# S5 input weights of eight blocks made in the last pair of heads, one round behind its turned states, and loaded by the S5 loop

## The chip, the cores and the metric

The kernel runs on the 8 cores of one Trainium2 chip. Every core runs the same program on its own window of 192 tokens and on the context tokens that this window needs, without talking to the others. The metric is the device time of the slowest core in microseconds (us). PE is TensorE, DVE is VectorE, ACT is ScalarE, POOL is GpSimd, and SP is SyncE, which here only issues DMAs.

## The reference

One layer of a bidirectional hybrid: a gated DeltaNet branch (8 heads, both directions) and an S5 branch (64 groups of 64 complex states and 16 channels, both directions) read the same normalised input, are merged by gates, and a SwiGLU mixer follows. What the change touches is the S5 branch's input matrix:

```
a_bar = jnp.exp(lam * dt)
b_bar = ((a_bar - 1.0) / lam)[..., None] * lax.complex(b_re, b_im)
bu = lax.complex(einsum('blgp,gnp->blgn', u, real(b_bar)),
                 einsum('blgp,gnp->blgn', u, imag(b_bar)))
hs = associative_scan over tokens of  a_bar * h + bu          # both directions
y  = einsum(real(hs), c_re) - einsum(imag(hs), c_im)
```

The kernel scans in steps of 8 tokens, so the input weights of a block are `b_bar` times the powers 0 to 7 of `a_bar`: 8 (direction, group) pairs x 8 powers x 16 channels on 128 state rows (real and imaginary parts), 1024 numbers a row.

## The kernel before

The program is a sequence of phases with a barrier of all engines between two of them: the input phase, the heads, S5, and the tail. Order on every engine is written out by hand; engines meet at semaphores, and each engine and each DMA queue works strictly in its program order.

**Heads.** `phase_heads` takes the 8 heads in 4 pairs (`g` = 0 to 3). Behind the preparation of a pair come 9 rounds (`ROUNDS`), 7 over context slots and 2 over the window. A round goes: PE multiplies the state with keys (L1223), DVE makes the right-hand side `rhs` (L1578), PE solves (L1239), ACT copies `u` (L1406), PE makes the state's update (L1257), DVE adds it (L1591). After rounds 0 to 6 DVE's `turn(j + 1, ...)` (L1564, L1567) mixes in the turned state `state_turn`, which POOL makes one for each slot (L1053, two buffers); `turn` waits for it through the semaphore `turn_z`:

```
def turn(j, state):
    n = (SLOTS + 1) * g + j
    dve.wait_ge(s.turn_z, n + 1)
```

Between these steps PE runs the projections of the next pair (`fill`, L284); in the last pair these are the 8 tiles of the S5 input `u`. Each weight tile is loaded by SP, split into a high and a low bf16 part by ACT (`split_high`, L260) and by POOL (`split_low`, L269), and POOL does the latter in its program order, in `free()`. In round 3 POOL also masks and scales the attention tiles (L1059, L1061).

**S5.** `phase_s5` takes 16 blocks of 4 groups. At first 16 gate tiles are multiplied, then comes a loop over blocks. For each block POOL scales the raw weights (`scaled_weights`, 6 instructions, L1824 to L1830) and multiplies the imaginary half with the powers (`input_weights`, L1718), DVE multiplies the real half and adds (`input_tables`, L1718 and L2058), PE turns the 8 squares (L1872), ACT copies them to `w1` (L1970), and PE multiplies the block's inputs (`chunk_inputs`, L1898). DVE then forms products and sums (L2105, L2108), small steps (L2114 to L2135), a scan (L2139) and its products (L2142). POOL's `output_weights` (L1847, L1849) makes the output side. SP loads raw weights (`load_weights`), a record of constants (`load_table`) and inputs for blocks ahead.

The loop's DVE stream works two blocks ahead for `input_tables(b + 2)`, and waits for PE's turned outputs of block `b - 2` (L2073) before the edge, the scan and the products of block `b`.

## Time and profile before

| | |
|---|---|
| median of 3 runs | 1414.83 us (1411.11 to 1416.5) |
| time of the profiled execution | 1415.32 us |
| its span (slowest core, core 5) | 1413.7 us |
| spans of the 8 cores | 1393.9 to 1413.7 us |
| busy, share of the span | PE 75%, PEld 61%, DVE 64%, ACT 41%, POOL 34% |
| rounds of the last pair of heads | from about 755 to 819 us in the span |
| S5 phase | from about 837 to 1159 us, its loop from about 902 us |

The span runs from the first to the last instruction of the slowest core; the rest of the time lies around it. The profile is one execution; busy shares are means over phases that have different limits.

### The profile page before, as it was taken

Reading aid. Unit: us, or ns where it says so; the run is one execution under the profiler, and the core shown is the slowest. Engines: PE = TensorE matmul, PEld = TensorE weight load, DVE = VectorE, ACT = ScalarE, POOL = GpSimd, SP = SyncE. Lnnn points to the kernel's source line nnn. Section 1 sums busy time; section 2 is a strip of 40 time slices with the busy share of each in tenths; the row PEclk is TensorE's granted clock in tenths of the full one; section 3 lists DMA queues with packets and bytes.
Section 4 is the critical chain, followed back from the end, with each engine's and each line's share of the span. In section 5 each row is a group of like instructions: output and inputs, shape, how many; then the busy total and the mean of one; then the engine's idle time right before and its main releaser. Section 6 shows DMA issues by size and latency. Waiting matters only on the chain. (4 is left out here: it accounts for less than half of the span.)

```text
span 1413.7 us, 31116 instructions; the slowest of 8 cores (1393.9 to 1413.7 us)
## 1 busy us (share of the span) xinstructions
PE 1059.7 (75%) x10826; PEld 861.7 (61%) x10826; DVE 905.2 (64%) x1996; ACT 582.8 (41%) x1274; POOL 478.3 (34%) x547
## 2 busy tenths in 40 slices
PE   3603988787788788878998958855667657789997
PEld 1202675566556675557666648844656556679996
DVE  5874767466774658465523315789899945667764
ACT  3242364433723364334624123323333326466653
POOL 1593234033131414042232315388788620000000
PEclk9755999789988999699999978767666768889999
DMA  8713130002010020003133238644555327857874
GB/s 254 213 40 138 52 98 17 17 16 75 17 32 16 31 61 17 17 17 89 29 76 68 46 86 226 183 116 122 147 140 145 108 52 199 298 166 254 264 245 138
DMA packets 91113, 152.85 MB, mean 108 GB/s; under 512 B 24400, under 2 KB 60640, under 8 KB 90832
## 3 DMA queue, kind: packets, MB, share of 16 engines
q1 hardware_dynamic: 73408, 144.20, 34.3%
q10 hardware_dynamic: 16896, 5.24, 1.8%
q0 software_dynamic: 656, 1.42, 0.5%
q8 instruction: 90, 1.47, 0.5%
q14 instruction: 63, 0.52, 0.1%
HBM read 136.91 MB, written 13.93 MB: 107 GB/s over the span
## 5 line engine op out<-in xcount | busy, mean ns | idle before, releaser
L284 PE MATMUL bank<-hn,w_pair 128*128 128x396 bf16 (+5 forms) x2112 | 368.2, 325 | 13.0 <-DVE k_ch L1471 6.3
L284 PEld LDWEIGHTS bank<-hn,w_pair 128*128 128x128 bf16 x2112 | 207.6, 103 | 122.2 <-issue 36.2
L260 ACT ACTIVATE w_pair<-w_raw 128x1024 bf16<-128x1024 f32 x156 | 162.6, 1046 | 142.6 <-PE tail_bank L284 31.8
L269 DVE TENSOR_TENSOR w_pair<-w_raw,w_pair 128x1024 bf16<-128x1024 f32 (+1 forms) x113 | 143.4, 1269 | 113.5 <-ACT w_pair L260 111.3
L269 POOL TENSOR_TENSOR w_pair<-w_raw,w_pair 128x1024 bf16<-128x1024 f32 x43 | 91.6, 2130 | 325.7 <-ACT w_pair L260 325.0
L300 PE MATMUL s_banks<-cond_silu,ada_raw 128*128 128x1 f32 x384 | 65.9, 303 | 45.1 <-ACT y_rows L1989 39.3
L300 PEld LDWEIGHTS s_banks<-cond_silu,ada_raw 128*128 128x128 f32 x384 | 65.0, 265 | 49.1 <-issue 49.1
L284 PE MATMUL tail_bank<-hn,w_pair 128*128 128x192 bf16 x1056 | 90.7, 249 | 3.4 <-DVE hn L2366 3.4
L284 PEld LDWEIGHTS tail_bank<-hn,w_pair 128*128 128x128 bf16 x1056 | 88.3, 99 | 5.9 <-issue 5.6
L1471 DVE SCALAR_TENSOR_TENSOR k_ch<-bank,conv_w_t,k_ch 128x128 f32<-128x128 f32 (+1 forms) x256 | 76.4, 353 | 18.2 <-ACT k_ch L1302 12.1
L1898 PE MATMUL s_banks<-u_block,w 128*128 128x137 f32 x256 | 61.9, 433 | 31.6 <-ACT w L1970 29.6
L1471 DVE SCALAR_TENSOR_TENSOR v_ch<-bank,conv_w_t,v_ch 128x128 f32<-128x128 f32 (+1 forms) x256 | 76.9, 353 | 13.0 <-ACT v_ch L1302 5.9
L1406 ACT ACTIVATE u<-bank 128x128 f32<-128x128 f32 x88 | 21.9, 278 | 151.4 <-PE bank L1239 150.8
L1898 PEld LDWEIGHTS s_banks<-u_block,w 128*128 128x128 f32 x256 | 57.6, 325 | 32.5 <-issue 32.4
L284 PE MATMUL s_banks<-hn,w_pair 128*128 128x192 bf16 x384 | 39.3, 272 | 17.9 <-PEq L219 12.7
L1591 DVE SCALAR_TENSOR_TENSOR state_chain<-state_chain,carry,bank 128x128 f32<-128x128 f32 x72 | 22.0, 344 | 44.6 <-PE bank L1257 44.4
L284 PEld LDWEIGHTS s_banks<-hn,w_pair 128*128 128x128 bf16 x384 | 37.6, 109 | 19.2 <-issue 18.3
L284 PE MATMUL tail_bank<-acts,w_pair 128*128 128x192 bf16 x528 | 45.1, 246 | 4.0 <-DVE w_pair L269 4.0
L1223 PE MATMUL bank<-state_chain,k_ch 128*128 128x128 f32 x112 | 21.7, 323 | 35.0 <-DVEq L1568 35.0
L284 PEld LDWEIGHTS tail_bank<-acts,w_pair 128*128 128x128 bf16 x528 | 43.1, 98 | 5.8 <-issue 5.6
L1847 POOL TENSOR_TENSOR cc<-c_signed,s_records 128x576 f32<-128x576 f32 x32 | 39.7, 1261 | 16.2 <-PE s_banks L1917 16.2
L1849 POOL TENSOR_TENSOR cc<-cc,cc_im 128x1152 f32<-128x1152 f32 x16 | 43.9, 2742 | 2.3
(392 smaller groups left out, 2233.3 us busy)
## 6 DMA issues: line engine op xcount, KB each, us to landing
w_raw<-in_w_gu SPq DMA_DIRECT2D x44, 512.0 KB, 4.8
w_raw<-in_w_qkvz SPq DMA_DIRECT2D x32, 512.0 KB, 4.0
ada_raw<-in_w_ada SPq DMA_DIRECT2D x24, 512.0 KB, 5.2
ada_raw<-in_w_ada_rows SPq DMA_DIRECT2D x16, 512.0 KB, 6.0
w_raw<-in_w_down SPq DMA_DIRECT2D x16, 512.0 KB, 4.6
u_block<-scratch_u SPq DMA_DIRECT2D x16, 320.0 KB, 4.8
x_t<-in_x SPq DMA_DIRECT2D x8, 560.0 KB, 16.7
scratch_u<-k_ch ACTq DMA_DIRECT2D x16, 272.0 KB, 3.9
```

What stands on the lines that cost most here:

```text
L260: act.activation(K.w_pair[:, q % PAIRS, 0, 0:kt, :], K.w_raw[:, q % RAW, 0:kt, :], ACT.Copy).then_inc(K.w_high, 1)
L269: eng.tensor_tensor(K.w_pair[:, q % PAIRS, 1, 0:kt, :], K.w_raw[:, q % RAW, 0:kt, :], K.w_pair[:, q % PAIRS, 0, 0:kt, :], ALU.subtract).th ...
L284: mm = pe.matmul(out, K.w_pair[:, q % PAIRS, w, k, :], x(a, k), start=begin and i == 0, stop=end and i == n - 1)
L300: mm = pe.matmul(out, raw[:, n % raw.shape[1], k, :], K.cond[:, k, 0:1], start=k == 0, stop=k == KT - 1)
L1223: pe.matmul(bank[:, c, 0:C], unit(k_ch[:, par, a], un, k_rev[:, a]), state_of(c, j), start=True, stop=True).then_inc(s.ks, 1)
L1406: act.activation(u[:, c, :], bank[:, c, C:2 * C], ACT.Copy).then_inc(s.u, 1)
L1471: o = dve.scalar_tensor_tensor(out=dst, in0=src, scalar=col, in1=dst, op0=ALU.mult, op1=ALU.add)
L1591: o = dve.scalar_tensor_tensor(out=sv, in0=sv, scalar=K.carry[:, un, PAIR * g + a:PAIR * g + a + 1], in1=bank[:, c, 2 * C:3 * C], op0=ALU. ...
L1847: pool.tensor_tensor(dst[:, rows, :, :], csign[:, b % 2, i, rows, :].unsqueeze(2).to_broadcast(sh), powers.unsqueeze(3).to_broadcast(sh), ...
L1849: pool.tensor_tensor(now, now, ctmp[:, :, :, :], ALU.subtract).then_inc(s_cc, 1)
L1898: mm = pe.matmul(x[:, d, g, :], w1[:, b % 2, n, :], u[:, b % U_RING, g, X_FROM[d]:X_FROM[d] + X5], start=True, stop=True)
```

## The change

For the last 8 of the 16 S5 blocks (`FIRST_AHEAD` = 8) the scaled weights and the finished input weights are made in the last pair of heads, in `phase_heads`, written to a DRAM scratch, and loaded by the S5 loop.

- ACT loads the constants' records of the 8 blocks into `v_ch` (6 DMAs, once V is turned) and their raw weights into `inv_l` and `inv_z` (2 DMAs, behind the last product of the inverse). All 8 DMAs count on `w_in`.
- POOL scales block `i` (`scale_weights(i)`, 6 instructions) right behind its turned state `i`. It waits for `w_in`, and from block 2 on for the finished weights of block `i - 2` (`w_made`) and for the end of that block's store (`w_out`), as two buffers in `mat` hold the blocks in turn.
- DVE multiplies block `j - 1` with the powers in round `j` (`weight_half`, 4 instructions, ahead of the state's update) and adds the halves at the round's end (`weight_sum`, 1 instruction).
- ACT stores a block as 128 rows of 1280 numbers (640 KB): block `j - 2` at the head of round `j`, the last one behind the rounds, and waits for the stores at the phase's end.
- In S5, `scaled_weights`, `input_weights` and `input_tables` are left out for blocks 8 to 15. SP loads only the output half of their raw weights, a record in 2 DMAs where it was 3, and two DMAs of finished weights (`load_made`, 512 KB and 128 KB).

```diff
@@ phase_heads, POOL
+                    def scale_weights(i):
+
+                        pool.wait_ge(s.w_in, 128)
+                        if i >= 2:
+                            pool.wait_ge(s.w_made, i - 1)
+                            pool.wait_ge(s.w_out[i % 2], 16 * (i // 2))
...
+                        pool.drain()
+                        pool.tensor_tensor(b1, ba, br, ALU.mult)
+                        pool.tensor_tensor(t1, bb, bis, ALU.mult)
+                        pool.tensor_tensor(b2, bb, brs, ALU.mult)
+                        pool.tensor_tensor(t2, ba, bi, ALU.mult)
+                        pool.drain()
+                        pool.tensor_tensor(b1, b1, t1, ALU.add)
+                        pool.tensor_tensor(b2, b2, t2, ALU.subtract)
+                        pool.drain().then_inc(s.w_scaled, 1)
+
                     for j in range(SLOTS + 1):
                         pool.wait_ge(s.state_in, 32 * (g + 1))
...
                         pool.tensor_scalar(z0[:, n % 2, :, :], s0[:, 1, :, :], K.const["turn"][:, j:j + 1], None, ALU.mult).then_inc(s.turn_z, 1)
+                        if g == HEADS - 1:
+                            scale_weights(j)
                         if j == 3:
@@ phase_heads, ACT
+                        if g == HEADS - 1:
+                            act.wait_ge(s.vt_full, len(GROUPS) * (g + 1))
+                            for d in range(2):
+                                kept = K.scratch_t[64 * d:64 * d + 64, FIRST_AHEAD:, :]
+                                act.dma_start(records[0:64, d], kept[:, :, 0:POWERS]).then_inc(s.w_in, 16)
...
+                        if g == HEADS - 1:
+                            act.wait_ge(s.l2f, 3 * (g + 1))
+                            for home, first, count in homes:
+                                src = K.i["s5_bc"][FIRST_AHEAD + first:FIRST_AHEAD + first + count, :, 0:2].rearrange("b p i n c -> p b (i n c)")
+                                act.dma_start(home[:, 0:count * 2 * P].rearrange("p (b f) -> p b f", b=count), src).then_inc(s.w_in, 16)
                         side()
+
+                        def store_weights(i):
+                            act.wait_ge(s.w_made, i + 1)
+                            act.dma_start(K.scratch_w[i], made(i)).then_inc(s.w_out[i % 2], 16)
+
                         for j, rnd in enumerate(ROUNDS):
                             side()
+                            if g == HEADS - 1 and j >= 2:
+                                store_weights(j - 2)
@@ phase_heads, DVE
+                    def weight_half(i, half):
+
+                        if half == 0:
+                            dve.wait_ge(s.w_scaled, i + 1)
+                        elif i:
+                            dve.wait_ge(s.w_made, i)
+                        for d in range(2):
...
+                            dve.tensor_tensor((made_im if half else made_sum(i))[:, rows], scaled(i, half)[:, rows, :].unsqueeze(2).to_broadcast(sh), powers, ALU.mult)
+
+                    def weight_sum(i):
+
+                        dve.drain()
+                        both = lambda t: t.rearrange("p n k c -> p (n k c)")
+                        dve.tensor_tensor(both(made_sum(i)), both(made_sum(i)), both(made_im), ALU.add).then_inc(s.w_made, 1)
...
                         if j < SLOTS:
                             dve.drain()
                             turn(j + 1, chain[:, :, :])
+                        if ahead and j:
+                            weight_sum(j - 1)
@@ phase_s5, SP
+                def load_made(b):
+                    i = b - FIRST_AHEAD
+                    sync.wait_ge(s_turned, max(b - 1, FIRST_AHEAD))
+                    sync.wait_ge(s_k, b - BS_RING + 1)
+                    sync.dma_start(wt[i % 2][:, :, :, :].rearrange("p n k c -> p (n k c)"), K.scratch_w[i][:, 0:8 * P]).then_inc(s_made[i % 2], 16)
+                    sync.dma_start(bs[:, b % BS_RING, :, :, :].rearrange("p i n c -> p (i n c)"), K.scratch_w[i][:, 8 * P:]).then_inc(s_made[i % 2], 16)
...
                         load_weights(b + 4)
                         load_table(b + 4)
+                    if FIRST_AHEAD <= b + 3 < NB:
+                        load_made(b + 3)
@@ phase_s5, POOL and DVE
                 for b in range(NB + 1):
-                    if b < NB:
+                    if b < FIRST_AHEAD:
                         scaled_weights(b)
...
-                    if b + 2 < NB:
+                    if b + 2 < FIRST_AHEAD:
                         input_tables(b + 2)
```

Three places show how rows move. On POOL, in the last pair of heads, the rows from the turned state of slot 0 to the attention tiles of round 3 stood so before (`state_turn` is the turned state, `w_pair` a split weight tile, `work` the attention tiles):

```order
L1053 TENSOR_SCALAR state_turn<-state_in,core_consts 128x256
L269 TENSOR_TENSOR w_pair<-w_raw,w_pair 128x1024 x2
L1053 TENSOR_SCALAR state_turn<-state_in,core_consts 128x256 x2
L269 TENSOR_TENSOR w_pair<-w_raw,w_pair 128x1024
L1053 TENSOR_SCALAR state_turn<-state_in,core_consts 128x256
```

The same engine in the changed kernel, from the end of block 0's scaling to the start of block 2's:

```order
L1089 TENSOR_TENSOR mat<-mat 128x128
L1090 TENSOR_TENSOR mat<-mat 128x128
L272 TENSOR_TENSOR w_pair<-w_raw,w_pair 128x1024 x2
L1099 TENSOR_SCALAR state_turn<-state_in,core_consts 128x256
L1084 TENSOR_TENSOR mat<-inv_l,v_ch 128x128
L1085 TENSOR_TENSOR mat<-inv_l,v_ch 128x128
L1086 TENSOR_TENSOR mat<-inv_l,v_ch 128x128
L1087 TENSOR_TENSOR mat<-inv_l,v_ch 128x128
L1089 TENSOR_TENSOR mat<-mat 128x128
L1090 TENSOR_TENSOR mat<-mat 128x128
L1099 TENSOR_SCALAR state_turn<-state_in,core_consts 128x256
L1084 TENSOR_TENSOR mat<-inv_l,v_ch 128x128
```

Each turned state and each split of a tile now stands behind the six instructions of the block before it. On DVE, from the second right-hand side of the rounds to the next one, there stood before:

```order
L1578 SCALAR_TENSOR_TENSOR rhs<-bank,neg_bg,v_tok 128x128 x2
L1591 SCALAR_TENSOR_TENSOR state_chain<-state_chain,carry,bank 128x128 x2
L1564 SCALAR_TENSOR_TENSOR state_front<-state_chain,core_consts,state_front 128x256
L1567 SCALAR_TENSOR_TENSOR state_chain<-state_chain,core_consts,state_turn 128x256
L1578 SCALAR_TENSOR_TENSOR rhs<-bank,neg_bg,v_tok 128x128 x2
```

And now (`inverse_low` holds the second half's products):

```order
L1666 SCALAR_TENSOR_TENSOR rhs<-bank,neg_bg,v_tok 128x128 x2
L1654 TENSOR_TENSOR mat<-mat,v_ch 128x512 x2
L1654 TENSOR_TENSOR inverse_low<-mat,v_ch 128x512 x2
L1683 SCALAR_TENSOR_TENSOR state_chain<-state_chain,carry,bank 128x128 x2
L1634 SCALAR_TENSOR_TENSOR state_front<-state_chain,core_consts,state_front 128x256
L1637 SCALAR_TENSOR_TENSOR state_chain<-state_chain,core_consts,state_turn 128x256
L1660 TENSOR_TENSOR mat<-mat,inverse_low 128x1024
L1666 SCALAR_TENSOR_TENSOR rhs<-bank,neg_bg,v_tok 128x128 x2
```

The four products stand between a right-hand side and the state's update, and the sum between the turned state and the next right-hand side. On ACT, the end of round 1 and the head of round 2 are now, with block 0's store behind the four stores of a `u` tile:

```order
L263 ACTIVATE w_pair<-w_raw 128x1024
L1366 ACTIVATE k_ch<-bank 128x8x24
L1368 ACTIVATE z_ch<-bank 128x192
L1375 DMA scratch_u<-k_ch 64x8x136
L1376 DMA scratch_u<-z_ch 64x8x24
L1375 DMA scratch_u<-k_ch 64x8x136
L1376 DMA scratch_u<-z_ch 64x8x24
L1465 DMA scratch_w<-mat 128x1280
L1473 ACTIVATE u<-bank 128x128 x2
```

Only the `scratch_w` row is new there; it stands ahead of the copy of `u` of round 2.

## Rows read from the trace of the kernel before

**Rows 1.** The page's head.

```profile
span 1413.7 us, 31116 instructions; the slowest of 8 cores (1393.9 to 1413.7 us)
```

**Rows 2.** Stretches: length, busy us of each engine, PE's clock share, DMA.

```profile
768.90:801.30 32.40, 28.37 (x202) 20.59 (x202) 13.06 (x33) 10.02 (x29) 12.40 (x18) 1.00 0.32 66
801.30:819.00 17.70, 17.50 (x129) 13.12 (x129) 4.52 (x17) 3.77 (x12) 2.12 (x1) 1.00 0.33 69
...
960.00:1032.00 72.00, 48.41 (x370) 44.18 (x371) 65.94 (x132) 24.28 (x75) 59.20 (x60) 0.67 0.54 142
```

**Rows 3.** Timeline of DVE: the sums of blocks 6 and 14 (start, us).

```profile
1006.31 2.02 DVE L2108 TENSOR_REDUCE slot_sums<-ctx_products 128x112 f32<-128x1792 f32 x1
...
1129.68 2.02 DVE L2108 TENSOR_REDUCE slot_sums<-ctx_products 128x112 f32<-128x1792 f32 x1
```

**Rows 4.** Timeline of DVE in the same rounds.

```profile
759.73 0.48 DVE L1564 SCALAR_TENSOR_TENSOR state_front<-state_chain,core_consts,state_front 128x256 f32<-128x256 f32 x1
...
768.25 0.69 DVE L1567 SCALAR_TENSOR_TENSOR state_chain<-state_chain,core_consts,state_turn 128x256 f32<-128x256 f32 x1
...
802.06 1.12 DVE L1578 SCALAR_TENSOR_TENSOR rhs<-bank,neg_bg,v_tok 128x128 f32<-128x128 f32 x4 [0.74 <-PE bank L1223]
```

**Rows 5.** Timelines of POOL and DVE: input weights with the other engine quiet.

```profile
844.62 0.40 POOL L1824 TENSOR_TENSOR b_scaled<-bc_block,s_records 128x128 f32<-128x128 f32 x1 [7.38 <-DMA bc_block<-in_s_bc]
...
846.66 0.46 POOL L1830 TENSOR_TENSOR b_scaled<-b_scaled,b_tmp 128x128 f32<-128x128 f32 x1
...
863.03 2.08 POOL L1718 TENSOR_TENSOR wt_im<-b_scaled,s_records 128x512 f32<-128x512 f32 x2 [0.24 <-issue]
...
907.75 1.28 DVE L1718 TENSOR_TENSOR wt_re<-b_scaled,s_records 128x512 f32<-128x512 f32 x2
909.11 1.23 DVE L2058 TENSOR_TENSOR wt_re<-wt_re,wt_im 128x1024 f32<-128x1024 f32 x1
```

**Rows 6.** Timeline of all engines, blocks 13 and 14 (last: idle before).

```profile
1123.31 0.21 DVE L2123 TENSOR_TENSOR slot_states<-slot_sums,slot_swapped 128x56 f32<-128x56 f32 x1
...
1127.24 2.21 DVE L2105 TENSOR_TENSOR ctx_products<-s_banks,s_records 128x448 f32<-128x448 f32 x4
...
1133.09 2.62 POOL L1849 TENSOR_TENSOR cc<-cc,cc_im 128x1152 f32<-128x1152 f32 x1
1133.16 2.63 DVE L2123 TENSOR_TENSOR slot_states<-slot_sums,slot_swapped 128x56 f32<-128x56 f32 x1
...
1133.98 3.99 PE L1898 MATMUL s_banks<-u_block,w 128*128 128x137 f32 x16 [3.17 <-ACT w L1970]
...
1138.36 0.26 DVE L2073 COPY y_block<-s_banks 128x96 f32<-128x96 f32 x1 [1.37 <-PE s_banks L1923]
...
1140.08 2.21 DVE L2105 TENSOR_TENSOR ctx_products<-s_banks,s_records 128x448 f32<-128x448 f32 x4
```

**Rows 7.** Timeline of ACT: ahead of round 0 (two), and behind round 8.

```profile
722.51 0.56 ACT L1372 ACTIVATE work<-bank,minus_low 128x352 f32<-128x352 f32 x1 [5.30 <-PE bank L1163]
...
752.07 0.59 ACT L1400 ACTIVATE inverse<-bank 64x512 f32<-64x512 f32 x1 [3.72 <-PE bank L1214]
...
819.30 0.60 ACT L1421 ACTIVATE osq<-bank 128x512 f32<-128x512 f32 x1 [2.44 <-PE bank L1261]
```

**Rows 8.** DMA issues from 740 to 832 us: KB each, median us to landing.

```profile
scratch_u<-k_ch ACTq DMA_DIRECT2D x10, 272.0 KB, 5.4
w_raw<-in_w_ga SPq DMA_DIRECT2D x5, 512.0 KB, 5.8
```

**Rows 9.** Timeline of POOL in the last pair of heads.

```profile
724.21 2.12 POOL L269 TENSOR_TENSOR w_pair<-w_raw,w_pair 128x1024 bf16<-128x1024 f32 x1 [4.78 <-ACT w_pair L260]
...
774.92 1.59 POOL L1059 TENSOR_TENSOR work<-work,tri 128x256 f32<-128x256 f32 x2 [5.80 <-ACT work L1418]
...
781.16 1.82 POOL L1053 TENSOR_SCALAR state_turn<-state_in,core_consts 128x256 f32<-128x256 f32 x2
```

**Rows 10.** DMA issues of the whole run, a small store.

```profile
scratch_y<-y_block SPq DMA_DIRECT2D x16, 48.0 KB, 2.3
```

More of the change, by code:

```diff
@@ L910, in phase_heads, with raw_weights, made, scaled @@
         s.stored = [K.sem("h_stored_0"), K.sem("h_stored_1")]
+        s.w_in, s.w_scaled, s.w_made, s.w_out = K.sem("w_in"), K.sem("w_scaled"), K.sem("w_made"), [K.sem("w_out_0"), K.sem("w_out_1")]
+        mat_flat, v_flat = (t.rearrange("p n c -> p (n c)") for t in (mat[:, :, :], v_ch[:, :, :]))
+        records = v_flat[:, 0:MADE_AHEAD * 2 * POWERS].rearrange("p (d b f) -> p d b f", b=MADE_AHEAD, d=2)
+        homes = ((ld[:, :, :].rearrange("p b c -> p (b c)"), 0, 4), (zd[:, :, :].rearrange("p b c -> p (b c)"), 4, 4))
+        def raw_weights(i, half):
+            home, first, _ = homes[i // 4]
+            at_ = (i - first) * 2 * P + half * P
+            return home[:, at_:at_ + P].rearrange("p (d g c) -> p d g c", d=2, g=GB)
+        def made(i):
+            return mat_flat[:, (i % 2) * 10 * P:(i % 2 + 1) * 10 * P]
+        def scaled(i, half):
+            return made(i)[:, (8 + half) * P:(9 + half) * P].rearrange("p (n c) -> p n c", c=P_S5)
+        made_sum = lambda i: made(i)[:, 0:8 * P].rearrange("p (n k c) -> p n k c", n=DG, c=P_S5)
+        made_im = e[:, :, :].rearrange("p n c -> p (n c)")[:, 0:8 * P].rearrange("p (n k c) -> p n k c", n=DG, c=P_S5)
+        scale_tmp = mat_flat[:, 20 * P:22 * P].rearrange("p (i d g c) -> p i d g c", i=2, d=2, g=GB)
+        def record(i, name):
+            a_, n_ = FIELD_AT[name]
+            return records[:, :, i, a_:a_ + GB * n_].rearrange("p d (g k) -> p d g k", k=n_)
         HEADS = H // PAIR
@@ L1045, in _ @@
                             free()
+                    def scale_weights(i):
[3 more added lines that the diff above has]
+                            pool.wait_ge(s.w_out[i % 2], 16 * (i // 2))
+                        br, bi, brs, bis = (record(i, n).to_broadcast([P, 2, GB, P_S5]) for n in ("b_re", "b_im", "b_re_signed", "b_im_signed"))
+                        b1, b2 = (scaled(i, half).rearrange("p (d g) c -> p d g c", d=2) for half in range(2))
+                        t1, t2 = scale_tmp[:, 0], scale_tmp[:, 1]
+                        ba, bb = raw_weights(i, 0), raw_weights(i, 1)
+                        pool.drain()
[7 more added lines that the diff above has]
+                        pool.drain().then_inc(s.w_scaled, 1)
                     for j in range(SLOTS + 1):
@@ L1574, in _ @@
                     side()
+                    def weight_half(i, half):
[4 more added lines that the diff above has]
+                        for d in range(2):
+                            rows, sh = slice(d * GB, (d + 1) * GB), [P, GB, L5, P_S5]
+                            powers = record(i, ("pa_re", "pa_im")[half])[:, d, :, L5 - 1::-1].unsqueeze(3).to_broadcast(sh)
+                            dve.tensor_tensor((made_im if half else made_sum(i))[:, rows], scaled(i, half)[:, rows, :].unsqueeze(2).to_broadcast(sh), powers, ALU.mult)
[3 more added lines that the diff above has]
+                        dve.tensor_tensor(both(made_sum(i)), both(made_sum(i)), both(made_im), ALU.add).then_inc(s.w_made, 1)
+                    ahead = g == HEADS - 1
                     for j, rnd in enumerate(ROUNDS):
@@ L1587, in _ @@
                         side()
+                        if ahead and j:
+                            weight_half(j - 1, 1)
                         for c, a, un, d in rnd:
@@ L1596, in _ @@
                             turn(j + 1, chain[:, :, :])
+                        if ahead and j:
+                            weight_sum(j - 1)
                         side()
@@ L1703, in field, with made_ready @@
             return tab[:, b % T_RING, :, a:a + GB * n].rearrange("p d (g k) -> p d g k", k=n)
+        def made_ready(eng, b):
+            i = b - FIRST_AHEAD
+            eng.wait_ge(s_made[i % 2], 32 * (i // 2 + 1))
         def table_ready(eng, b):
-            eng.wait_ge(s_t[b % T_RING], 48 * (b // T_RING + 1))
+            eng.wait_ge(s_t[b % T_RING], 16 * sum(3 if c < FIRST_AHEAD else 2 for c in range(b % T_RING, b + 1, T_RING)))
         late = lambda b, n: cc[:, b % CC_RING, n, 1:, :] if n < GB else cc[:, b % CC_RING, n, 0:L5, :]
@@ L1871, in turn_weights @@
                     for n in range(DG):
-                        mm = pe.transpose(turned[:, n, :], flat(wt[0][:, n, :, :]), K.ident[:, :])
+                        mm = pe.transpose(turned[:, n, :], flat(home[:, n, :, :]), K.ident[:, :])
                     mm.then_inc(s_turned, 1)
```

43 lines of the change are left out of this document (34 added, 9 removed).

## The prediction

> **What bounds the kernel now.** I read the page first, then a table of stretches, then the timelines of single engines in the two places that the change touches. The profiled execution took 1415.32 us with a span of 1413.7 [rows 1], so 1.6 us lie around the span; the median of the runs is 0.5 us lower, and the sum below, made against the profiled execution, is kept for the median too.
>
> The change takes work from the S5 loop and puts it into the rounds of the last pair of heads, so two stretches matter. In the S5 loop DVE is busy 65.9 of 72.0 us and POOL 59.2 [rows 2]: both are nearly full, and from block 6's sums to block 14's a block takes (1129.68 - 1006.31) / 8 = 15.4 us [rows 3]. In the rounds DVE is busy 13.1 of 32.4 us and POOL 12.4, which looks like room, but PE is busy 28.4 [rows 2], and each round is one chain: state, PE, right-hand side, PE, ACT, PE, state. From the turned state of round 1 (ends at 768.25 + 0.69 = 768.94) to that of round 6 (802.06 - 0.74 = 801.32) five rounds take 32.4 us, 6.5 each [rows 4]. All that lengthens a round moves the end of the phase, as every engine meets at its barrier.
>
> **What S5 gains.** For 8 blocks the loop loses on DVE 1.28 + 1.23 = 2.5 us, and on POOL six scalings from 844.62 to 847.12, 2.5 us, and 2.1 us of products [rows 5]. How far a block then falls is set by what is late next. Between blocks 14 and 15 neither engine makes input weights any more, and from products to products it took 1140.08 - 1127.24 = 12.8 us [rows 6]. There DVE waited 1.37 us for PE at L2073, behind inputs that PE could begin only after ACT's copy (3.17 us of waiting, 3.99 of matmuls): the chain sums, ACT's copy, PE's inputs, PE's turned outputs, scan, products. So I take 12.8 us for a block: 8 x (15.4 - 12.8) = 21 us less. The stretch even held a step of DVE that took 2.63 us beside POOL's 2.62 us addition, and 0.21 us one block earlier [rows 6], so POOL's remaining work is in the 12.8 already. The page "SBUF — State Buffer" of the Trainium skill (Who interferes with whom) says that DVE with two SBUF inputs and a reading POOL share one lock for a whole instruction; the two durations agree, and by that rule taking POOL's 4.6 us away could give back more than DVE's own 2.5, which is the second rival. SP has one issue more per block, and 384 KB more to load; DMA is half used there (0.54) [rows 2].
>
> **What the heads lose.** The durations are small; the waits are not.
>
> *The first scaling.* POOL's block 0 waits for all eight loads. The last two are issued by ACT after the inverse's last product, just behind the row at 752.07, so from 752.8 on [rows 7]. Two issues and a landing like the 5.8 us of a 512 KB load in this stretch [rows 8] end near 759.5. Then 2.5 us of scaling [rows 5], then the two splits of weight tiles that stood at 724 and later (2.1 us each), then the turned state (half of 1.82 for two) [rows 9]: 759.5 + 2.5 + 4.2 + 0.9 and handovers is 767.4, where DVE's `turn` began at 759.73 [rows 4]. That is 7.7 us. The splits delay no matmul, since a tile is split two tiles ahead.
>
> *Rounds 2 to 6.* Here the change closes a loop. The scaling of block `i` waits for the store of block `i - 2`; ACT can issue that only when the sum of block `i - 2` ends, at the end of round `i - 1`. The turned state that DVE needs at the end of round `i` stands behind this scaling on POOL. So a round becomes: landing of the 640 KB store, scaling 2.5, turned state 0.9, `turn` 0.9 (two steps of 0.48 [rows 4]), the sum 1.23 and its drain, 1.35, and 0.2 of handovers. The store is not in the trace. The 272 KB stores on the same queue took 5.4 us here, 512 KB loads 5.8 [rows 8]; the smallest bound is a 48 KB store, 2.3 us [rows 10], the largest 5.8 x 640 / 512 = 7.2. I take the nearest row, 5.4. A round is 5.4 + 2.5 + 0.9 + 0.9 + 1.35 + 0.2 = 11.3 us; five take 56.3. The page "DMA: Bandwidth & Descriptors" of the Trainium skill (Anatomy of one DMA) fits 2.0 us plus bytes over 436 GB/s for POOL's queue, an estimate of 3.5 us here; by it the result below would be 10 us lower. Nothing here shows that fit for ACT's queue.
>
> To that come, on POOL between scaling and turned state, the split behind rounds 2 and 5 (2 x 2.1), and in round 3 the attention tiles, from 774.92 to 781.16, 6.2 us [rows 9], which block 3's scaling now precedes. Sum 56.3 + 4.2 + 6.2 = 66.7 against 32.4: 34.3 us. DVE's four products (2.6 us) lie ahead of the state's update, where DVE has waited for PE in every round, and cost nothing while POOL is later; without that cover they would cost up to 1 us in round 4, where the attention multiply fills the gap.
>
> *The ends.* The sum ahead of the first such round, 1.35, less the 0.74 us that DVE waits for PE there anyway [rows 4], is 0.6. Behind round 8 the last sum and store stand on ACT before the square at 819.30 [rows 7]: 1.4 us. The six records' loads on ACT fall into 5.30 us in which it waits for PE [rows 7]; their issues would have to take 0.9 us each to reach past it, so I take nothing.
>
> *PE's clock.* In the rounds the granted clock is 1.00 with PE busy 88%, in the S5 loop 0.67 with 67% [rows 2]. In rounds twice as long PE is busy 42%. During them PE's part, 28.4 / 5 = 5.7 us, would be 8.5 at 0.67 and still be under the POOL chain; rounds 7 and 8, 17.7 us of pure PE [rows 2], would take up to 8.7 us more. Both ends are open, 0 and 8.7; I take 3, as PE soon has full work again.
>
> Heads: 7.7 + 34.3 + 0.6 + 1.4 + 3 = 47 us more. With a landing of 2.3 it is 31, with 7.2 it is 56, and the clock's ends move these by 3 down and 6 up.
>
> **The sum.** 1415.3 + 47 - 21 = 1441 us, 1.8% slower. (0.5%, 7 us, is about what a measurement of this kernel tells from no change.)
>
> **Rivals.**
>
> *The rounds hide it (faster).* The case of DVE's and POOL's idle time: were the turned state never late, heads would lose only the sums that outlast 0.74 us, 7 x 0.6 = 4 us, and the time would be 1415 - 21 + 4 = 1398. For it speaks that both engines are idle for more than half of the rounds. Against it: fixed parts of 5.9 us leave 0.6 us for the landing in a round of 6.5, and no transfer in the trace lands so fast. Even with the first wait, the splits and the attention tiles all hidden (7.7 + 10.4), the heads cost as much as S5 gains only where the landing is below 0.6 + (21 - 5) / 5 = 3.8 us. Chance 0.09.
>
> *S5 gains more.* If the lock between POOL and DVE, not PE's chain, sets 15.4, a block could fall to DVE's own work: 12.8 less the 2.4 us of the one blocked step [rows 6] is 10.4. That saves 8 x 5.0 = 40, and the time is 1422. For it: DVE at 92%. Against it: DVE waited for PE with that blocked step in its way. Chance 0.12, half of it near the bottom.
>
> *Made weights come late.* The 640 KB for block `b` are issued by SP in iteration `b - 3`, behind the load of raw weights and the records, and PE turns them one block later. If the landing (5.8 us and its share of a half-used DMA) ends 2 to 3 us behind PE's turn in each of 8 blocks, S5 gains nothing and the time is 1462. Before the change POOL waited for records on this queue, so it is not idle; PE's 3.17 us of waiting [rows 6] would cover some of it. Chance 0.13.
>
> The forecast itself, 1430 to 1454, has 0.66.
>
> **Numbers.** Slower takes the forecast, the late weights and half of the second rival, 0.85; the same takes that rival's other half and 0.02 of the first, 0.08; faster is 0.07. The range 1422 to 1459 leaves out the first rival and the far ends of the other two, 2 in 10.
>
> **What the new profile would show.** Right: POOL idle ahead of each scaling from block 2 on, released by the DMA into `scratch_w`, about 5 us after its issue; DVE idle ahead of L1634 for POOL's turned state in rounds 0 and 2 to 6, longest in round 3; rounds 2 to 6 of about 11 us, 13 with a split and 17 in round 3; the last pair's end some 45 us later; S5 blocks from 6 on at 12.8 us with DVE waiting for PE ahead of the copy of turned outputs (L2073 before). Wrong: turned states that are ready when DVE comes, landings under 3 us, or a loop whose PE waits for `wt_re` from `scratch_w`.

## The result, and the profile after

The changed kernel takes 1442.77 us (median; 1439.66 to 1446.28) where the kernel before takes 1415.75: a ratio of 1.0189 [1.0171, 1.0207], 27 us slower. Executions in which one die shows a lower granted clock than the other are left out of all ratios and times here, and of e7 below that leaves few.

The same views as before, of the slowest core, which is core 5 again. The page's head [rows 1]:

```profile
span 1444.8 us, 31179 instructions; the slowest of 8 cores (1420.3 to 1444.8 us)
```

A table of stretches [rows 2]: the 32.4 us that held rounds 2 to 6 before, the stretch from there into round 7 now, the rest of rounds 7 and 8, and 72 us of the S5 loop. The columns are length, busy us of PE, PEld, DVE, ACT and POOL, PE's granted clock, DMA share and GB/s.

```profile
768.90:801.30 32.40, 23.79 (x136) 18.52 (x137) 15.81 (x30) 8.26 (x23) 12.48 (x23) 0.75 0.33 98
801.30:845.76 44.46, 28.80 (x156) 20.64 (x154) 24.64 (x48) 4.04 (x12) 20.11 (x38) 0.77 0.26 86
845.76:864.00 18.24, 16.68 (x123) 12.03 (x121) 10.05 (x21) 4.98 (x16) 3.63 (x5) 1.00 0.46 138
...
999.00:1071.00 72.00, 49.58 (x409) 44.87 (x413) 63.16 (x137) 25.99 (x81) 46.65 (x41) 0.69 0.60 160
```

PE, busy 28.4 of 32.4 us before, is busy 23.8 in the first stretch and 28.8 of 44.5 in the second, at granted clocks of 0.75 and 0.77. Nothing new is busy in its place: the time is a wait.

It is a loop of waits: DVE waits for POOL's turned state, POOL's scaling waits for the store of a finished block, and that store waits for DVE's sum. The timeline of POOL in rounds 0 and 2 to 4 [rows 9]: L1084 is the first step of a block's scaling, L1099 the turned state, L1107 the attention tiles.

```profile
761.02 0.40 POOL L1084 TENSOR_TENSOR mat<-inv_l,v_ch 128x128 f32<-128x128 f32 x1 [41.12 <-DMA inv_z<-in_s_bc]
...
786.16 0.40 POOL L1084 TENSOR_TENSOR mat<-inv_l,v_ch 128x128 f32<-128x128 f32 x1 [12.10 <-DMA scratch_w<-mat]
791.04 0.92 POOL L1099 TENSOR_SCALAR state_turn<-state_in,core_consts 128x256 f32<-128x256 f32 x1
798.33 0.40 POOL L1084 TENSOR_TENSOR mat<-inv_l,v_ch 128x128 f32<-128x128 f32 x1 [6.37 <-DMA scratch_w<-mat]
801.06 1.41 POOL L1107 TENSOR_TENSOR work<-work,tri 128x256 f32<-128x256 f32 x2 [0.24 <-issue]
...
807.10 0.92 POOL L1099 TENSOR_SCALAR state_turn<-state_in,core_consts 128x256 f32<-128x256 f32 x1
813.60 0.58 POOL L1084 TENSOR_TENSOR mat<-inv_z,v_ch 128x128 f32<-128x128 f32 x1 [5.58 <-DMA scratch_w<-mat]
817.04 0.92 POOL L1099 TENSOR_SCALAR state_turn<-state_in,core_consts 128x256 f32<-128x256 f32 x1 [0.33 <-issue]
```

The timeline of DVE in the same rounds [rows 4]: L1634 and L1637 are `turn`, L1660 the sum of a made block.

```profile
769.19 0.48 DVE L1634 SCALAR_TENSOR_TENSOR state_front<-state_chain,core_consts,state_front 128x256 f32<-128x256 f32 x1 [6.84 <-POOL state_turn L1099]
...
779.23 0.48 DVE L1637 SCALAR_TENSOR_TENSOR state_chain<-state_chain,core_consts,state_turn 128x256 f32<-128x256 f32 x1
...
792.07 0.48 DVE L1634 SCALAR_TENSOR_TENSOR state_front<-state_chain,core_consts,state_front 128x256 f32<-128x256 f32 x1 [6.86 <-POOL state_turn L1099]
808.12 0.49 DVE L1634 SCALAR_TENSOR_TENSOR state_front<-state_chain,core_consts,state_front 128x256 f32<-128x256 f32 x1 [6.20 <-POOL state_turn L1099]
...
809.17 1.23 DVE L1660 TENSOR_TENSOR mat<-mat,inverse_low 128x1024 f32<-128x1024 f32 x1 [0.17 <-issue]
...
818.06 0.48 DVE L1634 SCALAR_TENSOR_TENSOR state_front<-state_chain,core_consts,state_front 128x256 f32<-128x256 f32 x1 [2.38 <-POOL state_turn L1099]
...
829.74 0.49 DVE L1634 SCALAR_TENSOR_TENSOR state_front<-state_chain,core_consts,state_front 128x256 f32<-128x256 f32 x1 [3.80 <-POOL state_turn L1099]
...
839.08 0.48 DVE L1634 SCALAR_TENSOR_TENSOR state_front<-state_chain,core_consts,state_front 128x256 f32<-128x256 f32 x1 [1.54 <-POOL state_turn L1099]
839.48 0.48 DVE L1637 SCALAR_TENSOR_TENSOR state_chain<-state_chain,core_consts,state_turn 128x256 f32<-128x256 f32 x1
```

The timeline of ACT has the store of the block that round 4's scaling waits for:

```profile
810.48 0.33 ACTq L1465 DMA_DIRECT2D scratch_w<-mat  x1
```

Round 4 can be followed step by step: DVE's sum of the block two before ends at 809.17 + 1.23 = 810.40, ACT issues its store at 810.48, it lands, POOL begins to scale at 813.60, the turned state ends at 817.96, DVE turns at 818.06. The turned states of rounds 1 and 6 end at 779.71 and 839.96: five rounds take 60.3 us, where it was 32.4.

The DMA issues from 740 to 890 us (KB each, median us to landing) answer to [rows 8]:

```profile
scratch_w<-mat ACTq DMA_DIRECT2D x8, 640.0 KB, 3.1
w_raw<-in_w_ga SPq DMA_DIRECT2D x6, 512.0 KB, 4.4
scratch_u<-k_ch ACTq DMA_DIRECT2D x10, 272.0 KB, 3.7
```

ACT's square behind the last round answers to the last row of [rows 7], and DVE's sums of blocks 6 and 14 to [rows 3]:

```profile
861.07 0.60 ACT L1490 ACTIVATE osq<-bank 128x512 f32<-128x512 f32 x1 [4.03 <-DVE mat L1660]
```

```profile
1046.64 2.02 DVE L2230 TENSOR_REDUCE slot_sums<-ctx_products 128x112 f32<-128x1792 f32 x1
...
1159.63 2.02 DVE L2230 TENSOR_REDUCE slot_sums<-ctx_products 128x112 f32<-128x1792 f32 x1
```

The square stands 41.8 us later than before, so the heads lost 41.8 us on this core. The eight blocks take 1159.63 - 1046.64 = 113.0 us, 10.4 less than the 123.4 before, where 21 were forecast. The timeline of PE in S5 shows one reason: ahead of the turn of made weights (L1991) it waits for their load, in seven blocks and 12.5 us in all. The three longest waits:

```profile
1114.93 1.94 PE L1991 MATMUL s_banks<-ident,wt_re 128*128 128x128 f32 x8 [4.86 <-DMA b_scaled<-scratch_w]
...
1129.39 1.22 PE L1991 MATMUL s_banks<-ident,wt_im 128*128 128x128 f32 x8 [2.11 <-DMA b_scaled<-scratch_w]
...
1143.16 1.33 PE L1991 MATMUL s_banks<-ident,wt_re 128*128 128x128 f32 x8 [2.18 <-DMA b_scaled<-scratch_w]
```

### The profile page after: what moved, and what is told of

The parts are those of the page before. It is cut to its first block and busy times, and to the rows that moved or that the text cites. A ratio compares the mean times of both kernels' runs of the same rounds, so it can differ in the third digit from the quotient of the medians.

```text
span 1444.8 us, 31179 instructions; the slowest of 8 cores (1420.3 to 1444.8 us)
## 1 busy us (share of the span) xinstructions
PE 1075.3 (74%) x10826; PEld 872.2 (60%) x10826; DVE 911.9 (63%) x2012; ACT 583.7 (40%) x1274; POOL 450.3 (31%) x531
## 5 line engine op out<-in xcount | busy, mean ns | idle before, releaser
L287 PE MATMUL bank<-hn,w_pair 128*128 128x396 bf16 (+5 forms) x2112 | 378.1, 331 | 14.8 <-DVE k_ch L1541 6.4
L287 PEld LDWEIGHTS bank<-hn,w_pair 128*128 128x128 bf16 x2112 | 212.0, 105 | 128.6 <-issue 44.3
L303 PE MATMUL s_banks<-cond_silu,ada_raw 128*128 128x1 f32 x384 | 62.9, 295 | 25.4 <-ACT y_rows L2110 19.1
L303 PEld LDWEIGHTS s_banks<-cond_silu,ada_raw 128*128 128x128 f32 x384 | 62.0, 255 | 30.0 <-issue 30.0
L1271 PEld LDWEIGHTS bank<-state_chain,k_ch 128*128 128x128 f32 x112 | 18.9, 237 | 66.3 <-issue 65.9
L287 PE MATMUL s_banks<-hn,w_pair 128*128 128x192 bf16 x384 | 40.2, 275 | 15.8 <-PEq L222 12.5
L287 PE MATMUL tail_bank<-acts,w_pair 128*128 128x192 bf16 x528 | 44.5, 246 | 2.1 <-DVE w_pair L272 2.1
```

The costliest lines, as they stand in the source:

```text
L287: mm = pe.matmul(out, K.w_pair[:, q % PAIRS, w, k, :], x(a, k), start=begin and i == 0, stop=end and i == n - 1)
L303: mm = pe.matmul(out, raw[:, n % raw.shape[1], k, :], K.cond[:, k, 0:1], start=k == 0, stop=k == KT - 1)
L1271: pe.matmul(bank[:, c, 0:C], unit(k_ch[:, par, a], un, k_rev[:, a]), state_of(c, j), start=True, stop=True).then_inc(s.ks, 1)
```

## The experiments

One core is a small sample, so this table takes the timelines of all 8 cores of each profiled execution: the mean start of the square behind the last round against before's 814.2 us (what the heads lose), the mean time from block 6's sums to block 14's (S5), PE's waits in S5 for made weights (mean per core), and the timed ratio to the kernel before.

| kernel | heads, us | S5, us | PE waits, us | ratio [95%] |
|---|---|---|---|---|
| before | 0 | 123.5 | - | 1 |
| the change | +42.7 | 110.4 | 8.9 | 1.0189 [1.0171, 1.0207] |
| e2 heads' half alone | +40.6 | 123.0 | - | 1.0281 [1.0222, 1.0339] |
| e3 S5's half alone | +1.8 | 110.5 | 6.7 | 0.9912 [0.9873, 0.9950] |
| e1 turned state first | +19.2 | 109.9 | 8.3 | 1.0052 [1.0027, 1.0077] |
| e6 three buffers | +25.1 | 110.3 | 7.8 | 1.0092 [1.0056, 1.0128] |
| e8 both of these | +16.4 | 110.1 | 7.4 | 1.0019 [0.9997, 1.0042] |
| e7 loads issued earlier | +43.0 | 108.4 | 0 | 1.0233 [1.0155, 1.0312] |
| e9 all three | +14.8 | 108.5 | 0 | 0.9986 [0.9964, 1.0009] |
| e10 and the sum later | +16.4 | 108.5 | 0 | 1.0015 [0.9994, 1.0036] |
| e11 e9, round 3 free | +10.9 | 108.5 | 0 | 0.9974 [0.9953, 0.9996] |
| e12 e11, POOL behind the sums | +10.0 | 182.9 | 0 | 1.0675 [1.0645, 1.0705] |
| e13 e11, POOL behind the copy | +13.2 | 102.7 | 0 | 0.9928 [0.9901, 0.9955] |
| e14 the change, S5's two edits alone | +42.2 | 102.6 | 0 | 1.0125 [1.0104, 1.0146] |

The heads column holds two things. What lies ahead of the rounds differs from core to core in every kernel: the first update of the state starts between 750.2 and 759.0 us on the cores of the kernel before, and its mean is 1.8 to 4.9 us later in all the others, e3 among them, whose heads load, scale and multiply nothing for S5. That part is not explained here, and kernels with the same heads differ by it (e11, e12 and e13: +10.9, +10.0 and +13.2). From the first update of the state to the ninth, the rounds themselves, the mean is 59.2 us before, 97.7 in the change, 96.7 in e2, 59.2 in e3, 72.8 in e1, 79.8 in e6, 69.3 in e8, 70.1 in e9, 72.5 in e10 and 66.0 in e11.

**The two halves apart (e2, e3).** In e2 the heads do all the new work and S5 makes all 16 blocks itself:

```diff
         NB = N_BLOCKS
+        FIRST_AHEAD = NB
```

> The heads' half of the change alone: the weights of the 8 blocks are made and stored in the last pair of heads, but the S5 loop makes all 16 blocks' weights itself, as before. It gives the cost of the heads without the gain of S5. Reading of the two traces (heads 42 longer, S5 shorter by 10 to 15): 1457 us, 42 above the kernel before. The prediction's own terms (47 and 21): 1462 us. If half of the loss lay in the S5 loop (late loads): 1435 us.

In e3 the loads, the scaling, the products and the sums are taken out of the heads; eight stores of what lies in the buffers stay, without their waits:

```diff
-                        if g == HEADS - 1:
-                            scale_weights(j)
...
-                            act.wait_ge(s.w_made, i + 1)
...
-                    ahead = g == HEADS - 1
+                    ahead = False
```

> The S5 half of the change alone: the heads load, scale, multiply and add nothing for S5, but ACT still stores 8 times 640 KB (of other data, so the S5 input of 8 blocks is not computed), without waiting; the S5 loop loads them as in the changed kernel. It gives the gain of S5, and what the stores' traffic alone costs. Theory A: 1400 to 1405 us, 10 to 15 below the kernel before, with the rounds as long as before. The prediction's term of 21: 1395 us. If the stores' traffic slowed the rounds: above 1410 us.

Measured: 1450.74 us (three executions, 1449.25 to 1460.4) and 1401.92 us. By the ratios e2 takes 39.8 us more than before (31 to 48) and e3 12.5 us less (7 to 18); the two add up to 27, the loss of the change, but loosely. The traces say it more closely: +40.6 and -0.5 us in e2, +1.8 and -13.0 in e3, 28.9 in all, where the change has +42.7 and -13.1. So the heads hold the loss and S5 the gain, each by itself. The stores alone cost the rounds nothing (59.2 us in e3 as before).

**The turned state ahead of the scaling (e1).**

```diff
                         pool.tensor_scalar(z0[:, n % 2, :, :], ...).then_inc(s.turn_z, 1)
-                        if g == HEADS - 1:
-                            scale_weights(j)
+                        if g == HEADS - 1 and j:
+                            scale_weights(j - 1)
```

> One edit to the changed kernel: POOL makes the turned state of slot j + 1 ahead of the scaling of block j, so that no turned state stands behind a scaling of its own round; all work, waits and buffers stay. Theory A (a turned state queued behind a scaling that waits for a store costs the rounds): DVE no longer waits for state_turn; the last pair of heads is 5 to 9 us longer than before the change (sums of 1.35 us that outlast 0.74 us of waiting, 7 of them, and 1.4 us behind round 8) instead of 42; time 1406 to 1412 us. Theory B (the added work itself, DVE's products and sums beside POOL's scalings, lengthens the rounds): the order does not matter, time 1438 to 1445 us.

Measured: 1421.81 us. The heads lose 19.2 us in place of 42.7, so the order is the larger part of the loss; but theory A's 1406 to 1412 was not reached. On DVE of the slowest core (core 6) one wait for a turned state of any length is left, that of round 3, where scaling and attention tiles now stand ahead of the turned state of round 4:

```profile
791.41 0.48 DVE L1636 SCALAR_TENSOR_TENSOR state_front<-state_chain,core_consts,state_front 128x256 f32<-128x256 f32 x1 [4.64 <-POOL state_turn L1099]
```

**A third buffer (e6), and both (e8).** A made block may also lie in `x_step`, so a scaling waits for the sum and the store of the block three before it:

```diff
-            return mat_flat[:, (i % 2) * 10 * P:(i % 2 + 1) * 10 * P]
+            return x_step[:, 0:10 * P] if i % 3 == 2 else mat_flat[:, (i % 3) * 10 * P:(i % 3 + 1) * 10 * P]
...
-                        if i >= 2:
-                            pool.wait_ge(s.w_made, i - 1)
-                            pool.wait_ge(s.w_out[i % 2], 16 * (i // 2))
+                        if i >= 3:
+                            pool.wait_ge(s.w_made, i - 2)
+                            pool.wait_ge(s.w_out[i % 3], 16 * (i // 3))
```

> The changed kernel with three buffers for made blocks instead of two (the third in space that is free in the rounds): the scaling of block i waits for the store of block i - 3, issued a round earlier, and for the sum of block i - 3; the order on every engine stays. Theory A (the loop sum, store, scaling, turned state, sum): the wait for the store goes from rounds 2 to 6, the wait for the raw weights in round 0 (about 8 us) and the attention tiles behind a scaling in round 3 stay: heads 15 to 20 us longer than before the change, time 1416 to 1424 us. Theory B (the added work itself): 1438 to 1445 us.

> The two edits that each took away part of the loss in the heads, together: the turned state ahead of the scaling, and a third buffer for a made block, so that a scaling waits for a store three blocks back. Theory A: the two cure different waits (the order that of VectorE for the turned state, the buffer that of the scaling for its store, which VectorE's first multiply waits for in rounds 3, 5 and 6): 1414 to 1419. Rival B: both cure the same wait, and what is left is VectorE's own 3.7 us of work in each round: 1421 to 1425, as with the order alone.

Measured: e6 1427.13 us, e8 1419.87. In e6 the loop of store, scaling and turned state no longer closes in each round: on the slowest core DVE waits over 5 us for a turned state in two rounds, not three, and 1.15 us at most in the others, not 3.80. In round 0 the first scaling still stands ahead, in round 3 the attention tiles.

```profile
768.08 0.48 DVE L1635 SCALAR_TENSOR_TENSOR state_front<-state_chain,core_consts,state_front 128x256 f32<-128x256 f32 x1 [6.60 <-POOL state_turn L1099]
798.97 0.48 DVE L1635 SCALAR_TENSOR_TENSOR state_front<-state_chain,core_consts,state_front 128x256 f32<-128x256 f32 x1 [6.56 <-POOL state_turn L1099]
```

Order and buffer save 23.5 and 17.6 us, both together 26.3: for the greater part they cure the same wait, as rival B of e8 had it, though e8's time lies between A's range and B's. e6 saved less than its theory A forecast.

**What is left in the heads (e11).** The time from one update of the state to the next, from the timelines of core 2 in five kernels, shows in which rounds it is lost (0-1 is the time from the update in round 0 to that in round 1):

| core 2, us | 0-1 | 1-2 | 2-3 | 3-4 | 4-5 | 5-6 | 6-7 | 7-8 |
|---|---|---|---|---|---|---|---|---|
| before | 7.2 | 7.6 | 7.6 | 6.2 | 7.0 | 5.1 | 8.9 | 9.6 |
| the change | 16.4 | 6.5 | 16.4 | 15.7 | 7.4 | 12.8 | 10.6 | 9.9 |
| e1 | 7.4 | 8.3 | 9.3 | 13.5 | 8.0 | 8.1 | 10.7 | 9.9 |
| e8 | 7.4 | 8.4 | 7.8 | 11.4 | 7.7 | 6.4 | 9.1 | 9.9 |
| e11 | 7.3 | 8.3 | 7.8 | 8.6 | 8.8 | 7.0 | 9.0 | 9.6 |

In e8 5.2 of the 8.9 us that the rounds of this core still lose are in the interval 3-4. (Another 9.5 us of this core's loss lie ahead of round 0, and the table does not hold them.) So e11, which contains e1, e6 and the earlier loads of e7, leaves round 3 without a block and makes the eighth behind the last round (`BLOCK_OF = {1: 0, 2: 1, 4: 2, 5: 3, 6: 4, 7: 5, 8: 6}`):

```diff
-                        if g == HEADS - 1 and j:
-                            scale_weights(j - 1)
+                        if g == HEADS - 1 and j in BLOCK_OF:
+                            scale_weights(BLOCK_OF[j])
```

> The three edits together, and no block made in round 3, where GpSimd has the attention tiles: the third block is scaled behind the turned state of round 4 and so on, one round later each, and the eighth block is scaled and multiplied behind the last round. Theory A (what is left of the loss in the heads is mostly one round, the one from the fourth update of the state to the fifth, which takes 11.4 to 13.3 us where it took 6.2, because the turned state of round 4 waits behind scaling and attention tiles): 4 to 6 us less than the three edits together, 1408 to 1413. Rival B (the loss moves to the rounds after it, or behind the last one, where the eighth block is now made): 1415 to 1419.

Measured: 1413.25 us, between the two ranges, and 2.4 us less than e9 below, where theory A wanted 4 to 6. In the traces its mechanism shows: 3-4 takes 8.6 us or less on all cores, and the rounds take 66.0 us in place of e9's 70.1. The ratio, 0.9974 [0.9953, 0.9996], is just below 1; its interval overlaps e9's, so the times alone do not tell the two apart.

**Made loads issued earlier (e7), the three together (e9), and the sum later (e10).** In S5, SP issues the loads of a made block in `toeplitz`, between the store of the kernel rows and the wait for it:

```diff
-                    if FIRST_AHEAD <= b + 3 < NB:
-                        load_made(b + 3)
...
                     sync.dma_start(K.scratch_k[b].rearrange("g p k c -> (g p) k c"), ks[:, :, :]).then_inc(s_kd, 16)
+                    if b == FIRST_AHEAD - 3:
+                        load_made(FIRST_AHEAD)
+                    if FIRST_AHEAD < b + 4 < NB:
+                        load_made(b + 4)
```

> The change as it was made, but SyncE issues the loads of a made block right behind the store of the kernel rows of the block four before, ahead of its wait for that store to land, and so some ten us earlier. Theory A: S5's eight later blocks lose what they still lose because the made weights come late (in the changed kernel's trace TensorE waits for them in seven blocks, 12.4 us in all): those waits go and the time falls by 5 to 9 us, to 1434 to 1438. Rival B: the blocks are held by other work (GpSimd's output weights beside VectorE, the state's loop), and TensorE's wait turns into another: 1440 to 1445, no gain.

> The three edits together: turned state first, third buffer, made loads issued earlier. Theory A (the edits act in two stages that follow each other, so they add): 1407 to 1413, faster than before by 0.2 to 0.6%. Rival B (the heads keep 18 us of loss and S5 its 12.5 us of gain): 1420 to 1424.

> As the three edits together, with VectorE's sum of a block moved from the place between the turn of the state and the next right sides to behind those right sides, and the store one round later. Theory A (the sum's 1.2 us stands where the chain waits only 0.7 us for TensorE, and behind the right sides it stands in a wait of 2 to 4 us): 3 to 5 us less than the three edits together. Rival B (VectorE is full in these rounds, wherever the sum stands): within 2 us of it.

e7's ratio has a wide interval and says little (the profiled execution took 1442.59 us); the trace says more. PE's waits for made weights are gone on all cores, but the eight blocks fall only from 110.4 to 108.4 us and now stand evenly at 13.6 us: rival B's other wait. e9 measured 1415.64 us, no different from before and between its two theories. e10, in which `weight_sum` stands behind the next right sides, measured 1419.05 us: no gain, so its theory A fails. That VectorE is full wherever the sum stands, as rival B said, was not followed further.

**What holds a block at 13.6 us (e12, e13, e14).** The timelines of POOL and DVE in e9, core 1, from 1072 to 1090 us (L2233 copies 8 numbers a row, L2235 are the sums, L2199 is DVE's copy of PE's turned outputs):

```profile
1073.26 2.29 POOL L1966 TENSOR_TENSOR cc<-c_signed,s_records 128x576 f32<-128x576 f32 x2 [6.28 <-PE s_banks L2043]
1075.51 2.29 POOL L1966 TENSOR_TENSOR cc_im<-c_signed,s_records 128x576 f32<-128x576 f32 x2
```

```profile
1074.61 0.98 DVE L2233 COPY slot_states<-h 128x8 f32<-128x8 f32 x1
1075.66 2.02 DVE L2235 TENSOR_REDUCE slot_sums<-ctx_products 128x112 f32<-128x1792 f32 x1
...
1084.34 0.26 DVE L2199 COPY y_block<-s_banks 128x96 f32<-128x96 f32 x1 [2.16 <-PE s_banks L2049]
...
1088.19 1.01 DVE L2233 COPY slot_states<-h 128x8 f32<-128x8 f32 x1
1089.27 2.02 DVE L2235 TENSOR_REDUCE slot_sums<-ctx_products 128x112 f32<-128x1792 f32 x1
```

Here POOL's first products of the output weights begin 1.35 us ahead of DVE's small copy, and the copy, on the chain to the sums, takes 0.98 us: it ends at 1075.59, right behind POOL's second product (1073.26 + 2.29 = 1075.55). e12 and e13 let POOL begin later, e12 by the first of these two waits, e13 and e14 by the second, which counts on a new semaphore behind the copy:

```diff
+                    if b >= FIRST_AHEAD:
+                        pool.wait_ge(s_sums, b + 1)
...
+                        pool.wait_ge(s_copied, b)
...
-                    dve.drain()
+                    dve.drain().then_inc(s_copied, 1)
```

> As the one with round 3 free, and in S5's eight later blocks GpSimd begins a block's output weights only when VectorE has its slot sums. Theory A (these blocks stand at 13.6 us and not at the 12.8 us of the last one because VectorE's copy of the state, 0.33 us by itself, takes 0.93 to 1.0 us beside GpSimd's products): the blocks fall to 12.8 to 13.0, the time by 4 to 6 us against the kernel with round 3 free. Rival B (the products now lie beside VectorE's scan and what follows it, or come late for TensorE): no gain, or up to 8 us lost.

> As the kernel with round 3 free; in S5's eight later blocks GpSimd begins the output weights of a block when VectorE has made its copy of the state in the block before (the run that waited for the slot sums waited for those of one block too late, and its 26.8 us blocks come from that). GpSimd then starts some 1.5 us later and ends at about the time at which TensorE needs the output weights. Theory A (the copy beside GpSimd's products is what holds these blocks at 13.6 us): blocks of 12.7 to 13.1 us and 4 to 7 us less than with round 3 free, 1406 to 1410. Rival B (GpSimd's products then end late, or lie beside VectorE's later steps): blocks of 13.4 us or more, and no gain.

> The change as it was made in the heads, and in S5 the two edits alone: the made blocks' loads issued earlier, and GpSimd's output weights behind VectorE's copy of the state. Theory A (the prediction's S5 term of 21 us missed because the copy waits beside GpSimd's products and because the made weights come late, and not for a reason that has to do with the heads): the eight blocks take 102 to 104 us where the change took 110 and the kernel before 123.5, so the term of 21 us is there in full, and the time is 1433 to 1438. Rival B (the blocks fall to 12.8 us only in a kernel whose heads end earlier, or what they gain is lost behind S5): 1440 to 1445.

e12 measured 1510.62 us: `b + 1` counts the sums of the same block, one block later than meant. The timelines of POOL and of PE show POOL waiting 19.54 us for DVE, and PE 14.06 us for POOL:

```profile
1072.31 2.29 POOL L1976 TENSOR_TENSOR cc<-c_signed,s_records 128x576 f32<-128x576 f32 x2 [19.54 <-DVE slot_sums L2245]
```

```profile
1079.95 1.08 PE L2021 MATMUL s_banks<-cc,b_scaled 128*32 128x128 f32 x16 [14.06 <-POOL cc L1978]
```

Its time says nothing on the copy, but where POOL is away the copy takes 0.16 to 0.17 us, not the 0.33 that e12's expectation gave it. e13 measured 1406.86 us, ratio 0.9928 [0.9901, 0.9955]: faster than both kernels. The same rows of POOL and of DVE there (core 2):

```profile
1061.49 2.29 POOL L1977 TENSOR_TENSOR cc<-c_signed,s_records 128x576 f32<-128x576 f32 x2 [5.50 <-DVEq L2245]
```

```profile
1061.16 0.16 DVE L2244 COPY slot_states<-h 128x8 f32<-128x8 f32 x1
1061.44 2.02 DVE L2246 TENSOR_REDUCE slot_sums<-ctx_products 128x112 f32<-128x1792 f32 x1
...
1070.12 0.26 DVE L2210 COPY y_block<-s_banks 128x96 f32<-128x96 f32 x1 [0.32 <-PE s_banks L2060]
...
1073.97 0.16 DVE L2244 COPY slot_states<-h 128x8 f32<-128x8 f32 x1
1074.25 2.02 DVE L2246 TENSOR_REDUCE slot_sums<-ctx_products 128x112 f32<-128x1792 f32 x1
```

The copy is 0.8 us shorter and a block 0.8 us: 12.8 us from sums to sums. In these rows no other step of the block gave time: from the sums to DVE's copy of the turned outputs it is 8.68 us in both kernels, and from there to the next sums, where the small copy stands, 4.93 us in e9 and 4.13 in e13. e14, the change with S5's two edits alone, measured 1434.64 us, as its theory A had it; its eight blocks take 102.6 us, 20.9 less than before. So the missing part of the S5 term has nothing to do with the heads.

## Why the prediction came out, and where it did not

1441 us were forecast and 1442.8 measured, with two misses of opposite sign: the heads lost 42 to 43 us, not 47, and S5 gained 13, not 21. The mechanism in the heads was the one described; that the total came within 2 us is luck, as the two misses mostly cancel.

**The first scaling** (7.7 us): DVE waits 6.84 us in round 0 where it waited 0.17 or less. Right in kind, 1 us too much.

**Rounds 2 to 6** (34.3 us): 60.3 - 32.4 = 27.9. From turn to turn they took 13.2, 16.1, 9.9, 11.7 and 9.3 us, where 13, 17, 11, 13 and 11 were forecast. The mechanism is the one described, and undoing it by order (e1) or by buffers (e6) takes most of the loss away: in the mean of the 8 cores the intervals 2-3 to 6-7 lose 29.4 us in the change, 12.7 in e1, 11.3 in e6 and 8.8 with both (e8).

The term that was mis-sized is the landing of the store: 5.4 us was taken from a 272 KB store, and the 640 KB store lands in 3.1 us at the median; from the store's issue to the scaling it was 4.8, 3.9, 3.1, 3.1 and 3.1 us in the five rounds. In this trace the 272 KB stores land in 3.7 us themselves; what else their 5.4 us before held was not followed. The kernel before also had a store that landed sooner than the bound of 2.3 us: 120 KB of kernel rows in 1.7 us at the median. The page "DMA: Bandwidth & Descriptors" of the Trainium skill (Anatomy of one DMA), whose fit for POOL's queue made 3.5 us an estimate for the 640 KB store, is nearer here than the row that I chose. A smaller miss goes the other way: from the start of a scaling to the end of the turned state, splits and attention tiles taken off, it was 3.6 to 4.4 us, not 3.4. The longest is round 4, where one step of the scaling (L1085) beside DVE's products took 0.84 us, and 0.40 in rounds 2, 3, 5 and 6. The splits (2.1 us each) and the attention tiles (801.06 to 807.12, 6.1 us) cost what was forecast, 4.2 + 6.2.

**The ends and the clock** (0.6 + 1.4 + 3 us): behind round 6 the square came 3.1 us later against the turned state than before. Of these, 0.6 stand ahead of the next right-hand side and 1.3 behind the last update, as forecast. Another 1.0 lies between the right-hand side and the update of round 7, and 0.3 in round 8. The granted clock did fall, to 0.75 and 0.77 in the two stretches from round 1 to the head of round 7, and it is 0.70 from 840.00 to 845.76, in that head alone; from 845.76 on it is 1.00, its upper level (2.4 GHz). So the clock's term there was about 1 us at most, not 3. Not forecast: some 1.2 us in round 1, in which that lower clock may have a part, and 2.8 us of shift ahead of round 0. In that shift 14 matmuls between two steps of the inverse take 4.88 us at a granted clock of 0.81 (747 to 756 us), and 3.19 before at 1.00; but that place differs from core to core in every kernel, and neither was tried by itself.

**S5** (21 us): this step failed. The forecast took the 12.8 us between blocks 14 and 15 [rows 6] as the length of all eight blocks and said that POOL's remaining work was already in it. It was, but at another place: there POOL's addition fell on a step that was not on the chain, while in the middle of the loop POOL's products fall on the copy that is. That costs 5.8 of the missing 8 us (108.5 to 102.7 in e11 and e13). The other 2 us are the third rival, made weights that come late (110.4 to 108.4 in e7): PE's waits for `scratch_w`, which the prediction named as a sign of being wrong, were there, 8.9 us a core, but their blocks (12.8 to 17.3 us on core 5) come to nearly the same sum as e7's even ones. These are the gains of the edits in this order, not shares of the change's own trace: there 25 of the 32 copies in blocks 10 to 13 take 0.16 or 0.17 us, and the long copies stand mainly in blocks 6 to 9. The second rival, a block below 12.8 us, did not show even with both removed.

The first rival, that the rounds hide the work, was priced at a landing below 3.8 us, and at the median of 3.1 us the landing was below it; the time still rose by 27 us, because that price also wanted the first wait, the splits and the attention tiles hidden, and none of them was; and it counted on 21 us from S5, where 13 came.

## What to carry to other kernels

Work put into idle time of an engine must stand behind what that engine hands to the critical chain, not ahead of it: the same instructions cost 43 us one place ahead of the turned state and 19 behind it. A buffer that is written out to DRAM needs as many copies as there are rounds from its first write to the landing of its store (here three), or the landing becomes part of each round. And the length of a loop's last iteration is no forecast for its middle, where the other engines' work falls on other steps.

## What the runs showed of the hardware

DVE's copy of 128x8 numbers took 0.16 to 0.17 us in blocks 7 to 14 of e13, where no product of POOL was running when it began, and 0.92 to 1.06 us in blocks 8 to 14 of e11, where one was. How long it takes is what is left of POOL's product: in e11 all 86 copies that began with more than 0.15 us of one still to run lasted that remainder and 0.02 to 0.04 us more. The sum over 1792 numbers a row right behind the copy took 2.02 us both beside POOL and without. The price in this loop was 0.8 us a block. The page "SBUF — State Buffer" of the Trainium skill (Who interferes with whom) counts copies among the instructions that can take the port pair shared with POOL, and says of the reduction that it never contends on this chip. The trace agrees on both.

In the heads, a store of 640 KB in 128 long rows landed sooner (3.1 us) than stores of 272 KB (3.7 us) on the same queue of ACT. The latter are issued four in a row with smaller ones; which of the two, rows or neighbours, makes the difference was not tried.
